# Squares of X summed over its blocks on VectorE ahead of one matmul, in a kernel of two transformer blocks

**Profiler page.** How to read it: one execution, slowest core, us unless ns; L and a number is a source line. 1 busy time by engine, 2 the same in 40 slices (tenths; PEclk the granted TensorE clock), 3 DMA queues, 4 the chain that set the end, 5 groups by cost and what they waited for, 6 DMA issues and landing times.

```text
span 3099.6 us, 33386 instructions
## 1 busy us (share of the span) xinstructions
PE 2948.3 (95%) x13722; PEld 2383.8 (77%) x13722; DVE 1140.8 (37%) x2052; ACT 1068.0 (34%) x1432; POOL 1241.4 (40%) x932
## 2 busy tenths in 40 slices
PE   7999997999999899998999989999989989899998
PEld 5888876666788788876888768888868867678886
DVE  6344125874224411004221166666641141242201
ACT  2222234335334422223222344444432243332222
POOL 2444431332234344543444423434424435444442
PEclk9999998899999999998999999999999999999999
DMA  5455221111112122221222212212112312212221
GB/s 234 183 193 213 103 82 61 55 68 55 62 43 95 68 95 96 99 103 56 99 104 97 95 52 82 82 69 82 69 55 95 109 71 107 82 68 97 102 101 68
DMA packets 41706, 290.51 MB, mean 94 GB/s; under 512 B 4561, under 2 KB 6865, under 8 KB 9426
## 3 DMA queue, kind: packets, MB, share of 16 engines
q1 hardware_dynamic: 36320, 257.17, 23.2%
q10 hardware_dynamic: 5234, 31.20, 2.5%
HBM read 286.26 MB, written 2.10 MB: 93 GB/s over the span
## 4 chain that ended last, share of the span: by engine, by line
PE 89%; DVE 5%; ACT 3%; issue 1%; POOL 1%; DMA 1%; SPq 0%; DVEq 0%; ACTq 0%
PE PS L208 25%; PE PS L210 25%; PE PS L209 25%; PE PS L1863 2%; POOL WLO L194 1%; ACT WHI L181 1%; PE PS L631 1%; PE PS L1650 1%; PE PS L2444 1%; PE PS L1879 1%; PE PS L575 1%; PE PS L1123 1%; PE PS L1416 1%; PE PS L1902 1%; PE PS L1622 1%
## 5 line engine op out<-in xcount | busy, mean ns | idle before, releaser
L194 POOL TENSOR_TENSOR WLO<-RAW,WHI 128x512 fp32r<-128x512 f32 x928 | 1241.2, 1369 | 1820.6 <-ACT WHI L181 1820.5
L208 PE MATMUL PS<-AHI,WHI 128*128 128x512 f32 (+1 forms) x2472 | 976.4, 395 | 40.5 <-DVE ALO L364 18.5
L210 PE MATMUL PS<-AHI,WLO 128*128 128x512 f32 (+1 forms) x2472 | 949.2, 384 | 0.0
L209 PE MATMUL PS<-ALO,WHI 128*128 128x512 f32 (+1 forms) x2472 | 949.0, 384 | 0.0
L181 ACT ACTIVATE WHI<-RAW 128x2048 fp32r<-128x2048 f32 x232 | 443.6, 1912 | 511.9 <-DMA RAW<-in_weights 489.7
L208 PEld LDWEIGHTS PS<-AHI,WHI 128*128 128x128 f32 x2472 | 469.1, 190 | 152.1 <-issue 35.3
L209 PEld LDWEIGHTS PS<-ALO,WHI 128*128 128x128 f32 x2472 | 469.7, 190 | 92.9 <-issue 7.0
L210 PEld LDWEIGHTS PS<-AHI,WLO 128*128 128x128 f32 x2472 | 468.8, 190 | 92.7
L208 PE MATMUL PS<-HHI,WHI 128*128 128x512 f32 x704 | 274.0, 389 | 0.3 <-DVE MOD L639 0.3
L210 PE MATMUL PS<-HHI,WLO 128*128 128x512 f32 x704 | 273.9, 389 | 0.0
L209 PE MATMUL PS<-HLO,WHI 128*128 128x512 f32 x704 | 273.9, 389 | 0.0
(11 more groups left out here) (419 smaller groups left out, 3477.5 us busy)
## 6 DMA issues: line engine op xcount, KB each, us to landing
RAW<-in_weights SPq DMA_DIRECT2D x232, 1024.0 KB, 4.8
MW<-in_w_mod ACTq DMA_DIRECT2D x10, 2560.0 KB, 10.0
MWF<-in_w_mod SPq DMA_DIRECT2D x8, 1024.0 KB, 14.8
MW<-in_w_mod SPq DMA_DIRECT2D x1, 2560.0 KB, 27.9
X<-in_xT SPq DMA_DIRECT2D x1, 2048.0 KB, 14.5
out_xT<-X ACTq DMA_DIRECT2D x8, 256.0 KB, 2.0
MEMT<-in_memT ACTq DMA_DIRECT2D x1, 1024.0 KB, 7.0
MASKB<-in_consts ACTq DMA_DIRECT2D x1, 576.0 KB, 3.7
```

The costliest lines, as they stand in the source:

```text
L194: m = pool.tensor_tensor(WLO[:, n % SLOTS, cols], RAW[:, n % SLOTS, cols], WHI[:, n % SLOTS, cols].bitcast(F32), ALU.subtract)
L208: pe.matmul(out, WHI[:, slot, cols], hi, start=first, stop=False)
L209: pe.matmul(out, WHI[:, slot, cols], lo, start=False, stop=False)
L210: return pe.matmul(out, WLO[:, slot, cols], hi, start=False, stop=last)
```

**Old kernel.**

| what | value |
|---|---|
| time, median of 3 runs | 3096.6 us (3096.38 to 3100.65) |
| the profiled execution: time, span | 3101.03 us, 3099.6 us |
| PE busy | 2948.3 us, 95% |
| DVE busy | 1140.8 us, 37% |
| ACT busy | 1068.0 us, 34% |
| POOL busy | 1241.4 us, 40% |
| share of PE in the chain that ended last | 89% |
| mean granted TensorE clock | 0.975 of full speed |

**Reference program.**

```python
def rmsnorm(x, g):
    x32 = x.astype(jnp.float32)
    y = x32 * lax.rsqrt(jnp.mean(x32 * x32, axis=-1, keepdims=True) + EPS)
    return (y * g.astype(jnp.float32)).astype(x.dtype)

def swiglu_2(h, w_in, w_down):
    gate, up = jnp.split(h @ w_in, 2, axis=-1)
    return (jax.nn.silu(gate) * up) @ w_down
...
        h = rmsnorm(x, ffn1_pre_g_2)        # first feed-forward of the second block
        x = x + 0.5 * rmsnorm(swiglu_2(h, ...), ffn1_post_g_2)
...
        h = rmsnorm(x, mem_pre_g_2)         # cross-attention to the memory
        x = x + rmsnorm(mem_cross_attention(h, mem_n, ...), mem_post_g_2)
        h = rmsnorm(x, ffn2_pre_g_2)        # second feed-forward of the second block
        x = x + 0.5 * rmsnorm(swiglu_2(h, ...), ffn2_post_g_2)
```

**Patch.** VectorE adds the squares of the eight blocks up in SSQ (ScalarE writes the square of block 0 there itself), and TensorE sums SSQ over the rows once, behind the products of the last block. ScalarE's wait for a free square buffer is now for VectorE's add. SSQ held the sum of the squares of Y before, so the first write waits for the matmul that read it.

```diff
             for d in range(DB):
                 act.wait_ge(*x_new(r, d))
                 act.activation(AHI[:, d], X[:, d], ACT.Copy, scale=mul[:, d:d + 1]).then_inc(*a_hi.up(t, d))
-                if d >= 4:
-                    act.wait_ge(*sq_sum(t, d - 4))
-                act.activation(SQX[:, d % 4], X[:, d], ACT.Square).then_inc(*sq.up(t, d))
+                if d >= 5:
+                    act.wait_ge(*x_ssq(t, d - 4))
+                elif d == 0:
+                    act.wait_ge(*y_sum(r))
+                act.activation(SQX[:, d % 4] if d else SSQ[:, :], X[:, d], ACT.Square).then_inc(*sq.up(t, d))
                 if d == 3:
                     feed()
-            act.wait_ge(*sq_sum(t, DB - 1))
+            act.wait_ge(*sq_sum(t))
...
                 dve.scalar_tensor_tensor(out=ALO[:, d], in0=X[:, d], scalar=mul[:, d:d + 1], in1=AHI[:, d].bitcast(F32),
                                          op0=ALU.mult, op1=ALU.subtract).then_inc(*a_lo.up(then.s, d))
+                dve.wait_ge(*sq(then.s, d))
+                if d:
+                    if d > 1:
+                        dve.wait_ge(*x_ssq(then.s, d - 1))
+                    dve.tensor_tensor(SSQ[:, :], SSQ[:, :], SQX[:, d % 4], ALU.add).then_inc(*x_ssq.up(then.s, d))
...
-        def add_squares(self, d):
-
-            pe.wait_ge(*sq(self.s, d))
-            pe.matmul(PS[:, self.bank], ONES[:, :], self.SQX[:, d % 4], start=d == 0, stop=d == DB - 1) \
-                .then_inc(*sq_sum.up(self.s, d))
+        def add_squares(self):
+
+            pe.wait_ge(*x_ssq(self.s, DB - 1))
+            pe.matmul(PS[:, self.bank], ONES[:, :], SSQ[:, :], start=True, stop=True).then_inc(*sq_sum.up(self.s))
...
                             u = block(bank(i, 2 + f), other, f, q)
                             if q == DB - 1:
                                 u.then_inc(*up_mm.up(k, i, f))
-                        before.add_squares(q)
+                    before.add_squares()
...
                         if b == DB - 1:
                             m.then_inc(*m_mm.up("q", h, f))
-                    if h == 0:
-                        norm.add_squares(b)
+                if h == 0:
+                    norm.add_squares()
```

More of the change, by code:

```diff
@@ L222, in build @@
         "y_copy", "y_sq", "y_ssq", "y_sum", "y_ln", "rin_y", "y_part", "x_new"))
-    y_mm = signal("y_mm")
+    y_mm, x_ssq = signal("y_mm"), signal("x_ssq")
     squares = {s: sb(f"SQ{s}", [P, 2, S], F32, R + 88) for s in (0, 1, 2, 4)}
@@ L377, in on_dve @@
                 low(DB - 1)
-        if then:
-            then.SQX = SQX
         on_pe()
```

**Effect.** Run time stayed within half a per cent, down by 0.33%.

The changed kernel took 3090.55 us (median of 20 runs, 3086.01 to 3096.08) where the kernel before, timed beside it, took 3100.6 us: ratio 0.9967, 95% interval 0.9960 to 0.9974. That is 10.05 us by the medians.

A forecast was written before the change was run, and what follows sets the result against it. The prediction took TensorE to bound the feed-forward stages and VectorE to become the memory stage's bound. Its sum was 3096.6 - 12.0 + 1.5 + 0.5 = 3086.6 us, with a range of 3082 to 3091.5.

The forecast's parts named there:

- A sum costs TensorE 0.86 us with its pause: Feed-forward stages: a block costs TensorE 3.63 us, its twelve products 2.77, the pair of matmuls for squares the other 0.86.
- 12.0 us go in the two feed-forward stages: Feed-forward stages: seven of eight sums of squares go in each, saving TensorE 6.0 us twice.
- VectorE's seven adds a stage fit in beside the products there: Feed-forward stages: with the adds VectorE needs about 2.55 us a block, still under TensorE's 2.77 us of products.
- up to 1 us of waits: Feed-forward stages: as adds stretch to 1.77 us beside GpSimd's work, a wait of 0 to 1 us once per stage.
- The allowance of 0.5 us: Feed-forward stages: the 0.5 us added in the forecast's sum, beside an allowed wait of 0 to 1 us per stage.
- the seven sums that go are worth nothing: Memory stage: VectorE becomes the bound over 1.39 us of products a block, so the 6.0 us saved come to nothing.
- the norm comes 1.5 us later: Memory stage: TensorE has 1.4 us of products behind the last low part, its sum coming about 1.5 us later.
- the last low part (ALO, which VectorE makes) end about 4.6 us later than before: Memory stage: behind six to seven adds, two or three stretched, the last low ends near 2542 instead of 2537.4 us.
- Nothing behind the stages changes relative to them: Behind the changed stages: no further gain or loss, and the kernel's end follows TensorE.

**Why the prediction was right in sum, and where it missed.**

The main cause of the measured 10.05 us (ratio 0.9967, 0.9960 to 0.9974) is that TensorE, which bounds the two feed-forward stages, no longer makes seven of eight sums of squares in each of them. From the Ln of Y's norm to the Ln of X's norm these stages took 37.54 and 40.84 us before and 31.49 and 34.51 us after: 12.38 us less. Against that, the memory stage became 1.74 us longer and the stretch behind it 1.67 us longer. The sum is 8.97 us, inside the interval of the ratio (8.1 to 12.4 us). With the change made in the feed-forward stages alone the kernel took 3084.0 us (ratio 0.9954, 0.9941 to 0.9966), and with it in the memory stage alone 3104.02 us (1.0016, 1.0007 to 1.0025).

Point by point:

- A sum costs TensorE 0.86 us with its pause, and 12.0 us go in the two feed-forward stages. Right: 6.05 and 6.33 us measured, and 6.04 and 6.31 us in a second trace. The cost of a sum is not the 0.59 us of one matmul's duration; it is what the start of the next block moved by, 3.63 us a block to 2.72 us.
- VectorE's seven adds a stage fit in beside the products there, with up to 1 us of waits. They fit. The allowance of 0.5 us was not needed. After the change the last low part of stage 3 ends at 1425.17 us and TensorE reaches that block at 1427.87, and with the adds made while TensorE still summed every block the two stages moved by 0.08 and -0.12 us. Leaving the adds out changed stage 3 by 0.02 us and stage 6 by 0.52 us, with no wait of TensorE between its blocks in either kernel.
- In the memory stage the seven sums that go are worth nothing, since VectorE becomes the bound, and the norm comes 1.5 us later. The sign and the size hold, 1.74 us measured, but the size holds by luck: two errors in the way there cancel. The forecast let the last low part (ALO, which VectorE makes) end about 4.6 us later than before, with two or three adds stretched beside GpSimd's work. Counted from the Ln of Y's norm it ended 3.4 us later, 26.58 us behind it and not 23.22, with one of the six adds ahead of it stretched, to 1.77 us. And it left out the clock. TensorE waited 5.45 us for low parts that stand behind VectorE's adds, 3.37 us of it behind the two adds of 1.77 and 1.75 us. But the last low part ended at 2534.78 us, and with six products of 0.23 us behind it the last sum could have come at about 2536.2. It came at 2537.43, while TensorE ran at the lower level for the first products behind its 3.37 us wait (three products every 1.28 us, later every 0.69; granted 0.50 from 2531.70 to 2534.80 us and 1.00 from 2535.10, 0.83 on average in this stage, 0.91 before). By that estimate some 1.3 of the 1.74 us are the clock's, and VectorE's chain alone delays the norm by about 0.4 where 1.5 were forecast.
- "Nothing behind the stages changes relative to them" is the step that failed. Sixteen score matmuls behind the memory stage's norm took 5.38 us and not 3.69, with a granted clock of 0.67 and not 1.00. No term of the forecast's sum is for the clock. In the feed-forward stages TensorE never paused between its blocks, and stage 3 was at the lower level at its start before and after alike (granted 0.50 from 1405.7 to 1411.0 us before, from 1405.8 to 1412.0 after) and at 1.00 behind that (from 1411.6 to 1418.3, from 1414.9 to 1430.6). The loss to the clock came in and behind the memory stage, which had the pauses. The score matmuls took 3.69 us in the three traces in which the memory stage's blocks followed each other without a wait (the kernel before, twice, and the one with only the feed-forward stages changed), and 5.38 us in the five in which they had at least one behind the first block. That is a pattern in eight traces; that the pauses, and not the time at which the matmuls come, make the clock fall is argued and not shown.
- The missed 1.7 us behind the memory stage, the 0.24 us in it, the 0.5 us of waits that did not come and the 0.4 us more from the feed-forward stages leave a sum of 9.0 us in the trace where 10.0 were forecast. The prediction's 3086.6 us stood on a kernel before of 3096.6 us, from three runs; timed in 20 runs it took 3100.6, and so the changed kernel came out 4 us above the forecast, at 3090.55, with almost the same difference.

What stays open. Without VectorE's adds the memory stage itself gained 2.24 us, but the kernel was no faster than the full change (3089.1 us, ratio 0.9965, 0.9955 to 0.9975), because 3.37 us were lost behind that stage; half of it is the slow score matmuls, the other half a second stretch at the lower clock some 110 us later, in which the last eight matmuls of probabilities and values took 5.40 us. With only the feed-forward stages changed there was such a late stretch too, and the same eight matmuls took 5.20 us. In the other six traces they took 3.70, behind the same wait of 2.37 us. So a wait of one length goes with either level, and what else decides was not tried.

**What to carry to other kernels.**

Moving work from TensorE to an idle engine paid here only where TensorE's own stream is what paces the stage: compare, stage by stage, the products of one block with the other engine's period including the new work (products of 2.72 us against VectorE's 2.5 us a block gained 6 us; products of 1.37 us against the same 2.5 lost 1.7 us). The other engine's period is not even. Where VectorE's adds took 1.77 us beside GpSimd's work and not 0.68, two of its low parts started 5.05 us apart in the memory stage, and TensorE waited 3.37 us. In stage 3, where TensorE lagged behind, two of them started 5.75 us apart (1415.55 and 1421.30 us), and it did not wait. Make such a change per stage and not everywhere; here the version with the memory stage left alone had the lowest median of all, 3084.0 us, though its interval still touches that of the full change. And where the change opens pauses in TensorE's stream, allow for the matmuls behind the pauses running at the lower clock as well: here sixteen of them took 5.38 us at a granted clock of 0.67, and 3.69 at 1.00. That the pauses are the cause was not shown.

**What the runs showed of the hardware.**

A VectorE add of two SBUF tiles of 128x512 f32 took 0.68 us alone (at 2518.58 us, kernel after) and up to 1.77 us in the memory stage while GpSimd made low parts of weights, and a product with one input in PSUM kept its 0.74 us in the same stretch (at 2529.89 us). GpSimd took longer too: its four pieces spanned 8.07 us in that stage after the change and 6.91 us before. The difference is in the first piece, 3.03 us and 1.85: in the kernel after, two of VectorE's adds ran beside it and took 0.68 us each (from 2523.64 and 2524.24 us), and the next two, from 2526.53 and 2528.22, took 1.77 and 1.75. So beside the first piece it was GpSimd's instruction that took longer (3.03 us, the shortest of the four 1.71), and beside the later ones VectorE's adds did.

With VectorE's adds made and every block still summed on TensorE, a single wait of 1.75 us among the memory stage's blocks, three blocks' work and then the usual wait of 2.85 us stood ahead of the scores, and these took 5.38 us at a granted clock of 0.68. In the kernel before, with the 2.85 us alone, they took 3.69 at 1.00.
